# Six modulation vectors spread to all partitions through DRAM instead of by matmuls with diagonals

### What does this kernel compute?

```python
c_act = jax.nn.silu(c)
for i in range(2):
    mod = c_act @ w_ada[i] + b_ada[i]
    sh1, sc1, g1, sh2, sc2, g2 = jnp.split(mod, 6, axis=-1)
    h = modulate(rmsnorm(x, norm_mix_g[i]), sh1, sc1)
    m = fourier_mixer(h, w_o) if i == 0 else retention_mixer(h, ...)
    x = x + g1[:, None, :] * m
    h = modulate(rmsnorm(x, norm_ffn_g[i]), sh2, sc2)
    x = x + g2[:, None, :] * swiglu(h, ...)
shf, scf = jnp.split(c_act @ w_ada_final + b_ada_final, 2, axis=-1)
return modulate(rmsnorm(x, final_norm_g), shf, scf)
```

### What does the change do?

VectorE copies each vector's column into `gates`. ScalarE's DMA queue stores it into a DRAM tensor `gate_rows` (1024 elements of 4 bytes, each by itself) and later loads the row back onto all 128 partitions (512 KB). Diagonals, matmuls and copies out of PSUM are gone, the PSUM jobs of the rows too, and the load of `decay` waits for the last hidden job of `ffn1`.

```diff
-            def gate_diagonals(gate, read=None, dg=dg):
...
+            def gate_columns(n, gate):
+
+                v.tensor_copy(gates[:, n, :], gate).then_inc(gate_cols, 1)
...
-            def gate_rows(name, row):
...
+            def store_gate(n):
+
+                act.wait_ge(gate_cols, n + 1)
+                act.dma_start(gate_rows[n].rearrange("(k p) -> p k", p=P), gates[:, n, :],
+                              allow_slow_non_contiguous=True).then_inc(gate_out, 16)
+
+            def load_gate(n, row, stored):
+
+                act.wait_ge(gate_out, 16 * stored)
+                act.dma_start(row[:], gate_rows[n:n + 1, :].to_broadcast([P, D])).then_inc(gate_in, 16)
...
-            gate_rows("rows0", 1)
...
-            gate_rows("rows2", 3, dgb)
...
-            down("down2", "h2", after={(2, 1): lambda: gate_rows("rows3", 4), (GROUPS - 3, 0): lambda: gate_rows("rows4", 5, dgb),
-                                       (GROUPS - 2, 0): lambda: gate_rows("rows5", 6)}, last=True)
+            down("down2", "h2", after={}, last=True)
...
             for w in range(W0["down2"], W0["down2"] + GROUPS - 1):
-                if w == W0["down2"] + 3:
-                    gate_rows("rows3", grow[1])
                 tick(w)
                 if w == W0["down2"]:
                     hidden_his("h2", GROUPS - 1)
-            gate_rows("rows4", gfin)
-            gate_rows("rows5", grow[0])
+                if w == W0["down2"] + 2:
+                    store_gate(3)
+                if w == W0["down2"] + 4:
+                    load_gate(3, grow[1], 4)
+            store_gate(4)
+            store_gate(5)
+            load_gate(4, gfin, 6)
+            load_gate(5, grow[0], 6)
             norm_squares(RQ["norm6"], 0, 13)
...
-            pool.wait_ge(tp_done, JOB["rows1"] + 2)
+            pool.wait_ge(tp_done, JOB["h1"] + GROUPS)
...
-                pe.wait_ge(sem("row_copied"), 12)
...
-            gated_post(0, use, w + GROUPS - 1, 9, grow[1][:], 8)
-            dve.wait_ge(sem("row_copied"), 12)
+            gated_post(0, use, w + GROUPS - 1, 9, grow[1][:], 4)
+            dve.wait_ge(gate_in, 96)
```

More of the change, by code:

```diff
@@ L130, in plan_psum @@
              ("norm2", 2, "norm"), ("dft1", 4, "split"),
-             ("rows0", 2, "row_copied"), ("norm2b", 2, "norm"), ("dft1b", 4, "split"),
-             ("norm3", 4, "norm"), ("h1", GROUPS, "split"), ("rows1", 2, "row_copied"),
-             ("norm4", 4, "norm"), ("sc", 4, "sc_read"), ("rows2", 2, "row_copied"),
+             ("norm2b", 2, "norm"), ("dft1b", 4, "split"),
+             ("norm3", 4, "norm"), ("h1", GROUPS, "split"),
+             ("norm4", 4, "norm"), ("sc", 4, "sc_read"),
              ("av", 8, "av_read"), ("ty", 8, "split"), ("norm5", 4, "norm"),
-             ("h2", GROUPS, "split"), ("rows3", 2, "row_copied"), ("rows4", 2, "row_copied"), ("rows5", 2, "row_copied")]
+             ("h2", GROUPS, "split")]
     for name, n, kind in table:
@@ L247, in program @@
         pt = [sb("pt_hi", 195.25, [P, 2, S], F32R), sb("pt_lo", 197.25, [P, 2, S], F32R)]
[L248 to L251, removed]
+        gates = sb("gates", 176.75, [P, 6, KT])
+        gate_rows = nc.dram_tensor("gate_rows", (6, D), F32, kind="Internal").ap()
         prod = sb("prod", 92, [P, 2, TT, 256])
@@ L346, in program @@
         cs_done = sem("cs_done")
-        dg_done = sem("dg_done")
+        gate_cols = sem("gate_cols")
+        gate_out = sem("gate_out")
+        gate_in = sem("gate_in")
         rot_done = sem("rot_done")
@@ L662, in wait_split @@
                 pe.wait_ge(lo_done, SPLIT[JOB[name]] + n)
[L664 to L671, removed]
             def hidden(name, jobs, j):
@@ L968, in _ @@
             ffn("ffn1", "h1", turn_tile("norm3", xn, 1, xn_done, 6), "norm3")
-            down("down1", "h1", after={(4, 1): lambda: gate_rows("rows1", 2),
-                                       (GROUPS - 3, 1): turn_tile("norm4", xn, 0, xn_done, 7)})
+            down("down1", "h1", after={(GROUPS - 3, 1): turn_tile("norm4", xn, 0, xn_done, 7)})
             turned_head(W0["rva"], USE["rva"], turn_tile("norm4", xn, 1, xn_done, 8), "norm4")
@@ L1327, in _ @@
                     hidden_his("h0", GROUPS - 1)
+                if c == 3:
+                    store_gate(0)
             post_squares(RQ["ffn"], 0, w + GROUPS - 1, USE["down0"], 4)
@@ L1360, in _ @@
                     dft_his("dft1", 0, (2, 3))
-                    gate_rows("rows0", grow[0])
+                    load_gate(0, grow[0], 1)
                 else:
@@ L1381, in _ @@
             for w in range(W0["down1"], W0["down1"] + GROUPS - 4):
-                if w == W0["down1"] + 4:
-                    gate_rows("rows1", grow[1])
+                if w == W0["down1"] + 5:
+                    load_gate(1, grow[1], 2)
                 tick(w)
+                if w == W0["down1"] + 2:
+                    store_gate(1)
                 if w == W0["down1"]:
@@ L1413, in head_his @@
                     turned(JOB["ty"] + 2 * hd + t, gt, hd, t)
-            gate_rows("rows2", grow[0])
+            store_gate(2)
             for gr in range(4):
@@ L1421, in _ @@
                 evacuate(gg[:, :, gr * RV:(gr + 1) * RV], USE["rg"] + gr, ACT.Silu)
+                if gr == 1:
+                    load_gate(2, grow[0], 3)
                 if gr == 2:
@@ L1567, in gated_post @@
                 ready(use, t, w, halves)
-                dve.wait_ge(sem("row_copied"), rows)
+                dve.wait_ge(gate_in, 16 * rows)
                 p = (use + t) % 2
@@ L1583, in mod_scale @@
                                             op0=ALU.add, op1=ALU.mult))
-            diagonals = [0]
-            def gate_diagonals(gate, read=None, dg=dg):
[L1588 to L1600, removed]
+            def gate_columns(n, gate):
+                v.tensor_copy(gates[:, n, :], gate).then_inc(gate_cols, 1)
             def hidden_los(jobs, j):
@@ L1806, in gate_u @@
                     v.tensor_tensor(u[:, t, :], u[:, t, :], vg[:, t, :], ALU.mult).then_inc(b_out, 1)
-            v.tensor_tensor(eyes[:], idn[:, 0:P // 2], idn[:, P // 2:P], ALU.add)
             dve.wait_ge(hg_in, 32)
@@ L1912, in _ @@
                     mod_scale(0, 8, colv("mix_g", 0, 8))
-                    gate_diagonals(mod[:, 16:24])
+                    gate_columns(0, mod[:, 16:24])
             post(RQ["ffn"], 0, USE["down0"], prow[:, 1, :])
@@ L1982, in boundary @@
                 norm_jobs(name, 1, scale, shift)
-            boundary(W0["fo"] + 3, USE["fo"], 6, grow[0][:], 2, RQ["norm3"], "norm3", moda[:, 1, :], mod[:, 24:32])
+            boundary(W0["fo"] + 3, USE["fo"], 6, grow[0][:], 1, RQ["norm3"], "norm3", moda[:, 1, :], mod[:, 24:32])
             ffn("ffn1", "h1")
@@ L1990, in _ @@
                     mod_columns(40, 48, 24)
-                    gate_diagonals(mod[:, 40:48], JOB["rows0"] + 2)
+                    gate_columns(1, mod[:, 40:48])
             mod_columns(48, 64, 32)
             mod_scale(2, 56, colv("mix_g", 8, 8))
-            boundary(W0["down1"] + GROUPS - 1, USE["down1"], 7, grow[1][:], 4, RQ["norm4"], "norm4", moda[:, 2, :], mod[:, 48:56])
+            boundary(W0["down1"] + GROUPS - 1, USE["down1"], 7, grow[1][:], 2, RQ["norm4"], "norm4", moda[:, 2, :], mod[:, 48:56])
             vr32 = as_f32(vr_hi[:])
@@ L2025, in _ @@
             mod_columns(64, 72, 36)
-            gate_diagonals(mod[:, 64:72], None, dgb)
+            gate_columns(2, mod[:, 64:72])
             dve.wait_ge(decay_in, 16)
@@ L2096, in last_columns @@
                 mod_scale(3, 80, colv("ffn_g", 8, 8))
-            boundary(W0["ro"] + 7, USE["ro"], 8, grow[0][:], 6, RQ["norm5"], "norm5", moda[:, 3, :], mod[:, 72:80],
+            boundary(W0["ro"] + 7, USE["ro"], 8, grow[0][:], 3, RQ["norm5"], "norm5", moda[:, 3, :], mod[:, 72:80],
                      last_columns)
@@ L2103, in _ @@
             mod_columns(88, 96, 48)
-            gate_diagonals(mod[:, 88:96])
+            gate_columns(3, mod[:, 88:96])
             w = W0["down2"]
@@ L2109, in _ @@
             mod_scale(4, 104, colv("fin_g", 0, 8))
-            gate_diagonals(moda[:, 4, :], None, dgb)
+            gate_columns(4, moda[:, 4, :])
+            gate_columns(5, mod[:, 96:104])
             tick(w + 5)
-            gate_diagonals(mod[:, 96:104], JOB["rows3"] + 2)
             tick(w + 6)
```

### What does the profiler show before the change?

How to read it: one execution, slowest core, us unless ns; L and a number is a source line. 1 busy time by engine, 2 the same in 40 slices (tenths; PEclk the granted TensorE clock), 3 DMA queues, 4 the chain that set the end, 5 groups by cost and what they waited for, 6 DMA issues and landing times.

```text
span 1130.7 us, 14049 instructions
## 1 busy us (share of the span) xinstructions
PE 1121.9 (99%) x5824; PEld 958.3 (85%) x5824; DVE 848.1 (75%) x971; ACT 544.5 (48%) x552; POOL 31.3 (3%) x51
## 2 busy tenths in 40 slices
PE   9999999999999999999999999999999999999997
PEld 7998998888888888888888888889988888888886
DVE  7899879977676767566677677479977866767675
ACT  6756456624644344355645353453433435434432
POOL 1000000000100000000000000000001000000000
PEclk9999999999999999999999999999999999999999
DMA  8864553457566778544477768557763664877760
GB/s 292 307 244 149 200 184 138 153 190 299 186 250 272 283 275 307 206 147 149 149 254 269 300 259 325 194 210 289 294 221 112 242 242 162 306 291 262 308 234 38
DMA packets 37967, 259.82 MB, mean 230 GB/s; under 512 B 4240, under 2 KB 4752, under 8 KB 7440
## 3 DMA queue, kind: packets, MB, share of 16 engines
q1 hardware_dynamic: 36000, 251.67, 60.3%
q0 software_dynamic: 1616, 7.08, 1.7%
q10 hardware_dynamic: 288, 0.17, 0.1%
HBM read 257.86 MB, written 1.05 MB: 229 GB/s over the span
## 4 chain that ended last, share of the span: by engine, by line
PE 97%; DVE 1%; issue 1%; DMA 1%; ACT 0%; SPq 0%; POOLq 0%; POOL 0%; DVEq 0%
PE pair L488 28%; PE pair L481 20%; PE pair L571 12%; PE pair L553 12%; PE pair L518 5%; PE pair L514 5%; PE pair L591 4%; PE tp L639 3%; PE tp L727 3%; PE tp L1010 1%; PE tp L754 1%; PE tp L986 1%; DMA raw<-stream 1%; PE pair L854 1%; PE pair L948 1%
## 5 line engine op out<-in xcount | busy, mean ns | idle before, releaser
L1470 DVE TENSOR_TENSOR w_lo<-raw,w_hi 128x2048 fp32r<-128x2048 f32 x180 | 409.4, 2288 | 79.3 <-ACT w_hi L1038 78.9
L1038 ACT ACTIVATE w_hi<-raw 128x2048 fp32r<-128x2048 f32 x180 | 344.5, 1917 | 229.1 <-DMA raw<-stream 133.2
L488 PE MATMUL pair<-w_hi,ht_lo 128*128 128x512 f32 x456 | 177.9, 390 | 0.0
L488 PE MATMUL pair<-w_lo,ht_hi 128*128 128x512 f32 x456 | 177.6, 389 | 0.0
L488 PE MATMUL pair<-w_hi,ht_hi 128*128 128x512 f32 x456 | 177.4, 389 | 0.0
L1479 DVE SCALAR_TENSOR_TENSOR raw<-raw,crow 128x1024 f32<-128x1024 f32 x112 | 132.3, 1219 | 0.3 <-DMA raw<-stream 0.3
L488 PEld LDWEIGHTS pair<-w_hi,ht_lo 128*128 128x128 f32 x456 | 85.6, 188 | 18.0 <-DVE ht_lo L1530 0.5
L488 PEld LDWEIGHTS pair<-w_lo,ht_hi 128*128 128x128 f32 x456 | 85.6, 188 | 17.9
L488 PEld LDWEIGHTS pair<-w_hi,ht_hi 128*128 128x128 f32 x456 | 85.6, 188 | 17.5
L481 PE MATMUL pair<-w_hi,ht_lo 128*128 128x512 f32 x328 | 92.6, 404 | 0.0
L1156 ACT ACTIVATE prod<-pair 128x512 f32<-128x512 f32 x33 | 19.7, 598 | 149.6 <-PE pair L488 149.6
(11 more groups left out here) (318 smaller groups left out, 1807.0 us busy)
## 6 DMA issues: line engine op xcount, KB each, us to landing
raw<-stream SPq DMA_DIRECT2D x236, 1024.0 KB, 4.9
raw<-stream SPq DMA_DIRECT2D x8, 256.0 KB, 6.3
xres<-x SPq DMA_DIRECT2D x2, 512.0 KB, 5.0
prow<-rows POOLq DMA_DIRECT2D x1, 1024.0 KB, 9.2
xres<-x POOLq DMA_DIRECT2D x2, 512.0 KB, 5.1
dt<-decay POOLq DMA_DIRECT2D x1, 1024.0 KB, 9.1
csr<-dft POOLq DMA_DIRECT2D x1, 768.0 KB, 6.0
sgw<-sg_wT POOLq DMA_DIRECT2D x1, 512.0 KB, 5.6
```

Of the source, the lines that this page charges most:

```text
L488: mm = pe.matmul(pair[use % 2][:, t, :], a[:, 4 * c + k, t * P:(t + 1) * P], b[:, w % WS, k * 512:(k + 1) * 512], start=(c == 0 and k == 0 ...
L1038: sc.activation(w_hi[:, w % WS, :], raw[:, n % RAW, :], ACT.Copy).then_inc(hi_done, 1)
L1470: v.tensor_tensor(w_lo[:, w % WS, :], raw[:, n % RAW, :], whi32[:, w % WS, :], ALU.subtract).then_inc(raw_done, 1)
```

### How long did it take before?

| what | before |
|---|---|
| median of 3 runs | 1132.64 us |
| span of the profiled execution | 1130.7 us |
| busy: PE, PEld, DVE, ACT | 1121.9, 958.3, 848.1, 544.5 us |
| PE's share of the chain that ended last | 97% |
| 1 MB chunk `raw<-stream`, issue to landing (median) | 4.9 us |
| `out<-outb`, issue to landing: 512 KB, 128 KB | 2.6, 2.0 us |
| DMA share from 1100 to 1112 us | 0.00 |

### What was predicted before the run?

The prediction took TensorE to bound the kernel: 2.5 us saved on its matmuls, less 0.3 us for last rows about 0.6 us late, half perhaps hidden, gave 1130.4 us; range 1129.3 to 1135 us.

### Faster or slower?

New time over old: 1.0089, so slower.

The changed kernel took 1142.65 us (median of 5 runs, 1142.36 to 1144.96) against 1132.64 us before: the ratio is 1.0089, 95% interval 1.0078 to 1.01. It is 10 us slower.

What follows compares the result with a forecast made beforehand.

Steps and rivals of the forecast that it cites:

- The step that failed: Last two stores: 128 packets per engine at 37 ns, 4.7 us, plus 2.6 us for a landing.
- four stores with time to spare: First four of the six stores and loads: claimed to have tens of microseconds to spare.
- the last two rows are on the path: Kernel's end: stores after ScalarE's last weight chunk, then loads, take 12.2 us against 11.6 us; rows about 0.6 us late.
- the need: VectorE's multiplication by the final scale needs both last rows, at 1115.7 us before the change, forecast at 1113.2.
- the end of the last rounding: ScalarE can store the last two only after its last weight chunk, ended at 1103.2 before, forecast at 1101.6.
- The strongest way to the other side: Single 4-byte elements into DRAM cost 100 ns instead of 37; last rows land 8.7 us late; time 1138 us.
- the gain: TensorE's time between neighbours: four pairs of matmuls at 0.46 us and one at 0.65 us go, 2.5 us.
- The four pairs inside down-projections: Pairs of matmuls with a diagonal on TensorE, claimed to save 0.46 us each.
- the first pair: Matmul pair at 511 us: free, because the transposes behind it waited for VectorE until 512.03 anyway.
- The pair before the gate projection: Matmul pair on TensorE before the gate projection, claimed to save 0.65 us.

### Why was the prediction wrong?

**The main cause.** The forecast was 1130.4 us, the time 1142.65. A vector is stored as 1024 single elements of 4 bytes that lie side by side in DRAM. Such a store landed in 10.6 us (median of six), and beside it the weight stream fell from some 400 to between 0 and 171 GB/s for 11.5 us. With the same number of single elements 64 bytes apart the stores landed in 4.2 us and the kernel took 1130.95 us; with each partition's 8 values in one run of 32 bytes, 3.2 us and 1130.8 us.

**The step that failed.** The prediction priced the stores by the engines' time per packet, 37 ns from a queue with packets of some 600 bytes, and put the last two stores at 4.7 us and 2.6 us for a landing, 7.3 us. The engines indeed passed the packets faster than that, both stores within 2 us, but they landed only after 9.5 us. A packet's time on the engine did not tell here when a small write was done. It is the Trainium skill, "DMA: Bandwidth & Descriptors", "Rules for kernel authors", that says a strided last dimension becomes one descriptor per element; the trace agrees, 7392 packets against 2016 with runs of 32 bytes, 896 fewer for each of six stores. By the Trainium skill, "DMA: Bandwidth & Descriptors", "Specifications", writes below 512 bytes are read, changed and written back; the runs show that this cannot be the whole price, since 4-byte elements 64 bytes apart are as small and cost the kernel nothing.

**The second miss: four stores with time to spare.** The prediction said that the first four stores had tens of microseconds to spare. Their rows had; the weight stream had not. Around each of the four the chunks of the stream took 11.1 to 13.1 us to land (medians of two to five chunks). The second and the third store cost TensorE no wait, and the first cost it two waits of 0.2 us. Behind the fourth, in the last down-projection, ScalarE waited 10.0 us for a weight chunk, where it had waited 3.5 us for TensorE before. The chunks after it came late, too, and TensorE ran dry for 2.08 us; when it went on, its granted clock was 0.50 for 3 us, the lower of its levels. The changed kernel's windows before and after that wait (span, busy time and count of PE, PEld, DVE, ACT, POOL, then clock, DMA share, GB/s):

```profile
1100.00:1110.80 10.80, 10.59 (x47) 8.46 (x46) 7.46 (x10) 3.99 (x3) 0.00 (x0) 1.00 0.67 232
1113.30:1116.30 3.00, 3.00 (x7) 2.42 (x8) 0.00 (x0) 0.00 (x0) 0.00 (x0) 0.50 0.00 0
```

And TensorE's waits of the whole changed kernel (total, times, longest, in us):

```profile
PE pair L591 <- DVE w_lo L1469: 2.3, 2, 2.1
...
PE tp L996 <- DVE ar_lo L2018: 0.7, 1, 0.7
```

The first line is the stall, absent before the change. The fall of the clock is not part of the pattern: in a second trace of the changed kernel TensorE waited 2.29 us at the same place and went on at a granted clock of 1.00. With the first four stores left out the kernel took 1135.33 us, so they cost up to 7.3 of the 11.9 us. In the traced execution 1.4 us of these stood before the first store; the second execution, 1139.86 us, is only 4.5 us above the kernel without them.

**The end.** That the last two rows are on the path was right, and so was the need: VectorE wanted them at 1113.70 where nothing was late, and 1113.2 was forecast. But the stores left at 1108.9 instead of 1101.6, because the held stream had pushed the last weight chunk back, and took 10.2 us until the loads could leave; VectorE then waited 5.65 us. From the first of these stores to VectorE's product it was 17.1 us, against 12.2 forecast. (The stores need not wait for the end of the last rounding, as the prediction had it: with runs of 32 bytes they left at 1100.3, as it began.) With only the last two stores as single elements the wait was 4.89 us and cost 4.5 us of time. The strongest way to the other side that the prediction named, dear single elements, was the right one; its price per packet (100 ns, 1138 us; its terms add up to 1138.5 to 1138.8) was the wrong mechanism. For the last two stores it was too much, 8.7 us late against a cost of 4.5 us, and it left the early stores out; that its time comes within 5 us of the measured one is luck.

**What was right: the gain.** 2.5 us were forecast for TensorE's matmuls. With the store harmless (32-byte runs) the span fell by 2.0 us, 1130.7 to 1128.7, and TensorE again had 97% of the chain that ended last. The four pairs inside down-projections gave it, 0.5 us each; the first pair was free, as forecast. The pair before the gate projection, put at 0.65 us, gave nothing: where it had run, TensorE now waits 0.7 us for VectorE's `ar_lo`, 0.2 before. In both cases of harmless stores the whole change is worth 0.16 to 0.19%.

**Left open.** Whether neighbouring small writes queue up in DRAM or on the way there was not tried; the runs show only that 64 bytes of distance in DRAM, at the same number of packets, remove it. Shorter distances were not tried, nor single neighbours from one partition. In the kernel with elements 64 bytes apart the rows were loaded from an input, so a load that reads such a spread row is not measured. The kernel with runs of 32 bytes holds each vector in another order, so it shows the price of the layout and not a finished program.

### What carries over to other kernels?

A tiny store can hold up a full stream: price it by its landing time, and look at what was issued behind it on the same engines, on any queue, before calling it off the path. If a column must become a row through DRAM, don't write it as neighbouring single elements; lay it out so that each partition writes its values in one run, or spread the elements. And work removed from TensorE pays only where no other engine's result is due right behind it.

### What did the runs show of the hardware?

- Two stores of 4 KB in single elements: packets moved within 2 us, landed after 9.5 us; one such store beside the stream took the rate from about 400 to at most 171 GB/s for 11.5 us.
- With the same elements 64 bytes apart: 4.2 us (median) to land, and no chunk of the stream held long enough behind a store for TensorE to wait.
- After a wait of 2.08 us TensorE, granted the full clock until then, worked at 0.50 for 3 us, so the stall cost it about 1.5 us beyond the wait (seven matmuls in 3.12 us, at 0.227 us each before). In a second trace of the same kernel a wait of 2.29 us was followed by a granted clock of 1.00.
